# The first block of a four-layer transformer by slices of 256 channels, its modulation as columns computed on TensorE

**Profile.** The page is one execution under the profiler, slowest core; times in us unless marked ns, Lnnn a source line. Parts: engine busy times, 40 slices in busy tenths (PEclk is TensorE's granted clock), DMA queues, the critical chain, the costliest instruction groups (busy, mean ns, idle before and its releaser), DMA issues.

```text
span 2642.1 us, 33396 instructions
## 1 busy us (share of the span) xinstructions
PE 2614.3 (99%) x13499; PEld 2184.4 (83%) x13499; DVE 2027.2 (77%) x2314; ACT 1338.6 (51%) x1514; POOL 0.8 (0%) x6
## 2 busy tenths in 40 slices
PE   7999999999999999999999999999999999999998
PEld 4888877888888877888888899888888889997887
DVE  6878888878777888877877767777787786867844
ACT  3445566544445566544544534555454454456543
POOL 0000000000000000000000000000000000000000
PEclk9999999999999999999999999999999999999999
DMA  8986855777776864688687758548768767774752
GB/s 303 321 283 224 285 202 176 257 272 251 269 272 223 297 235 154 231 279 283 222 289 265 262 195 278 186 140 294 266 212 284 266 228 258 237 239 131 249 199 85
DMA packets 316450, 634.17 MB, mean 240 GB/s; under 512 B 12419, under 2 KB 76099, under 8 KB 316297
## 3 DMA queue, kind: packets, MB, share of 16 engines
q1 hardware_dynamic: 303760, 620.78, 68.4%
q10 hardware_dynamic: 12536, 11.25, 1.5%
HBM read 630.88 MB, written 8.97 MB: 242 GB/s over the span
## 4 chain that ended last, share of the span: by engine, by line
PE 94%; DVE 4%; issue 1%; DMA 1%; ACT 0%; SPq 0%; DVEq 0%; ACTq 0%
PE bank L1581 21%; PE bank L1583 20%; PE bank L1582 20%; PE acc L1581 9%; PE acc L1583 9%; PE acc L1582 8%; PE bank L1719 1%; PE bank L1642 1%; DVE w_both L1048 1%; PE bank L1890 1%; DVE softmax L1283 1%; DMA x<-in_x 1%; PE acc L1812 0%; PE bank L1665 0%; PE acc L1872 0%
## 5 line engine op out<-in xcount | busy, mean ns | idle before, releaser
L1048 DVE TENSOR_TENSOR w_both<-raw,w_both 128x2048 fp32r<-128x2048 f32 x412 | 942.0, 2289 | 413.9 <-ACT w_both L607 413.4
L607 ACT ACTIVATE w_both<-raw 128x2048 fp32r<-128x2048 f32 x412 | 786.7, 1913 | 479.4 <-PE bank L1583 314.3
L1581 PE MATMUL bank<-w_both,h 128*128 128x512 f32 x1888 | 750.5, 398 | 2.0 <-DVE h L1154 2.0
L1583 PE MATMUL bank<-w_both,h 128*128 128x512 f32 x1888 | 736.7, 390 | 0.0
L1582 PE MATMUL bank<-w_both,h 128*128 128x512 f32 x1888 | 735.9, 390 | 0.0
L1581 PEld LDWEIGHTS bank<-w_both,h 128*128 128x128 f32 x1888 | 355.0, 188 | 76.5 <-issue 3.7
L1583 PEld LDWEIGHTS bank<-w_both,h 128*128 128x128 f32 x1888 | 354.8, 188 | 75.3
L1582 PEld LDWEIGHTS bank<-w_both,h 128*128 128x128 f32 x1888 | 355.4, 188 | 70.5 <-issue 1.0
L1092 DVE SCALAR_TENSOR_TENSOR ada_sum<-raw,c_act,ada_sum 128x512 f32<-128x512 f32 x476 | 357.5, 751 | 16.5 <-DMA raw<-in_w_ada_all 2.4
L1581 PE MATMUL acc<-w_both,y 128*128 128x512 f32 x896 | 353.3, 394 | 0.0
L1583 PE MATMUL acc<-w_both,y 128*128 128x512 f32 x896 | 349.4, 390 | 0.0
(11 more groups left out here) (219 smaller groups left out, 2393.9 us busy)
## 6 DMA issues: line engine op xcount, KB each, us to landing
raw<-in_w_ada_all SPq DMA_DIRECT2D x136, 1024.0 KB, 5.2
raw<-in_w_in SPq DMA_DIRECT2D x128, 1024.0 KB, 5.4
raw<-in_ffn_down_all SPq DMA_DIRECT2D x88, 1024.0 KB, 5.1
raw<-in_ffn_gate_all SPq DMA_DIRECT2D x80, 1024.0 KB, 5.1
raw<-in_ffn_up_all SPq DMA_DIRECT2D x80, 1024.0 KB, 5.9
raw<-in_ffn_side_all SPq DMA_DIRECT2D x16, 1024.0 KB, 5.2
raw<-in_w_branch SPq DMA_DIRECT2D x12, 1024.0 KB, 7.1
first_w<-in_w_ada_all SPq DMA_DIRECT2D x8, 1024.0 KB, 14.4
```

Source lines behind the costliest of these rows:

```text
L607: activate(halves_of[n][0], src, ACT.Copy).then_inc(high_ready.sem, 1)
L1048: tensor(halves_of[n][1], raw_of("unit", s, k, 0)[0], halves_of[n][0].bitcast(F32), ALU.subtract).then_inc(low_ready.sem, 1)
L1581: mm(dst, a_h, b_h, start=start, stop=False, skip_group_check=True)
L1583: return mm(dst, a_l, b_h, start=False, stop=True, skip_group_check=True)
```

**Timings so far.**

- median of 3 runs: 2643.68 us (2643.59 to 2643.74)
- the profiled execution, its own time: 2643.91 us, span 2642.1 us
- PE busy: 2614.3 us, 99%
- DVE busy / ACT busy: 2027.2 us, 77% / 1338.6 us, 51%
- chain that ended last: PE 94%, DVE 4%, issue 1%, DMA 1%
- high part of a unit (ACT, L607): 1913 ns mean
- low part of a unit (DVE, L1048): 2289 ns mean
- DMA: 634.17 MB, mean 240 GB/s

**Computes.**

```python
c_act = jax.nn.silu(c)
for l in range(DEPTH):
    mod = (c_act @ w_ada[l] + b_ada[l]).reshape(B, N_MOD, D_MODEL)
    h = modulate(rms_norm(x, norm_gain[l, 0]), mod[:, 0], mod[:, 1])   # h * (1 + scale) + shift
    x = x + 0.5 * mod[:, 2][:, None, :] * swiglu(h, ffn_w_gate[l, 0], ffn_w_up[l, 0], ffn_w_down[l, 0])
    ...
def swiglu(h, w_gate, w_up, w_down):
    return (jax.nn.silu(h @ w_gate) * (h @ w_up)) @ w_down
```

**Patch.** The loads are ordered as x, then four slices, each of one FFN unit (256 channels of gate and up weights, regrouped on the host) and 2 MB of modulation weights (shift and scale for the same 256 channels). TensorE alone forms the modulation: the weight tile is the stationary operand and c one moving column, so shift and scale come out as columns with channels on partitions, 32 such products for a slice. x is only scaled by its norm before it is turned; VectorE then applies shift and scale as per-partition scalars to the turned x, and the gain and bias come as columns too. The first FFN block runs slice by slice, and the products for slice q + 1 stand between the matmuls for tokens 0 to 127 and 128 to 255 of slice q. VectorE sums no modulation weights here.

```diff
+        turned_x = nc.alloc_sbuf_tensor_at("turned_x", [P, 8, S], F32, offset=y_at)
...
+        first_params = shift_all[:, 0:24]
+        first_mod = shift_all[:, 32:48].rearrange("p (q a t) -> p q a t", q=4, a=2)
...
-            if s == 0:
-                k = {1: 2, 2: 1}.get(k, k)
+            if s == 0 and k < 4:
+                return t["ffn_first"][k], 2
...
-        FIRST_AT = (0, D, 512, D + 512)
-        first_bias = [gate_all[0:1, 0:512], temp[0:1, 0:512], gate_all[0:1, 512:1024], temp[0:1, 512:1024]]
-
         def first_acc(q):
-            return acc[:, 512 * q:512 * q + 512]
+            return acc[:, 512 * q:512 * q + 4]
+
+        first_bias = first_params[:, 0:16].rearrange("p (a t) -> p a t", a=2)
...
-                    c0 = FIRST_AT[q]
-                    sp.dma_start(first_w[:, q, 4 * part:4 * part + 4],
-                                 ada_cols[0][:, 4 * part:4 * part + 4, c0:c0 + 512]
+                    sp.dma_start(first_w[:, q, 4 * part:4 * part + 4], t["first_w"][q][:, 4 * part:4 * part + 4]
                                  ).then_inc(first_landed[q][part].sem, 16)
...
-            first_load(0)
-            first_load(1)
             sp.dma_start(x[:, :, :], t["x"].rearrange("b (t p) n -> p (b t) n", p=P)).then_inc(x_landed.sem, 16)
-            load(0)
-            load(1)
-            first_load(2)
-            first_load(3)
+            for q in range(4):
+                load(q)
+                first_load(q)
             for m, (what, s, k, part) in enumerate(items):
-                if m >= 2:
+                if m >= 4:
                     load(m)
...
-                    act.wait_ge(first_done.sem, 2 if k < 4 else 4)
+                    act.wait_ge(first_done.sem, k - 1)
...
-                high(s, 4)
-                silu(0, 1)
-                high(s, 5)
-                high_of_hidden(0, 0)
+                    high(s, 4)
+                    silu(0, 1)
+                    high(s, 5)
+                    high_of_hidden(0, 0)
+                else:
+                    high_of_hidden(0, 0)
+                    silu(0, 1)
...
-            def shift_out(half):
-                act.wait_ge(first_done.sem, 2 * half + 1)
-                activate(shift_all[:, 512 * half:512 * half + 512], first_acc(2 * half), ACT.Copy
-                         ).then_inc(first_shift.sem, 1)
+            def first_highs(q):
+                for tile in (2 * q, 2 * q + 1):
+                    act.wait_ge(first_made.sem, tile + 1)
+                    activate(h_high[:, tile, :], turned_x[:, tile, :], ACT.Copy).then_inc(first_high.sem, 1)
 
             root_table()
             for tt in range(TT):
                 norm(0, tt)
-            shift_out(0)
             high(0, 0)
-            high_of_h(0, 0, 0)
-            high_of_h(0, 1, 0)
-            high(0, 1)
+            for half in range(2):
+                act.wait_ge(h_turned.sem, h_turned.at(0, h_count(0, 1, half)))
+                activate(turned_x[:, 4 * half:4 * half + 4, tokens(1)], fours(turn_bank(0, 1, half)), ACT.Copy
+                         ).then_inc(x_turned_act.sem, 1)
             act.wait_ge(table_ready.sem, 2)
             for layer in range(2):
                 act.dma_start(tables[20 * layer:20 * layer + 8], tok_f[8 * layer:8 * layer + 8, 0:TAB]
                               ).then_inc(tables_stored.sem, 16)
                 act.dma_start(tables[20 * layer + 8:20 * layer + 20],
                               tok_f[12 * layer:12 * layer + 12, 4 * TAB:5 * TAB]).then_inc(tables_stored.sem, 16)
-            shift_out(1)
-            high(0, 2)
-            high_of_h(0, 0, 1)
-            high(0, 3)
-            high_of_h(0, 1, 1)
+            first_highs(0)
+            for q in range(1, 4):
+                high(0, q)
+                first_highs(q)
+            high(0, 4)
+            high(0, 5)
...
-            def first_sum(q, tiles):
-
-                w, to = first_w[:, q], tiles[0]
-                for k in tiles:
-                    if k % 4 == 0:
-                        dve.wait_ge(first_landed[q][k // 4].sem, 16)
-                    if k == to:
-                        ins = nc.vector.tensor_scalar(w[:, k, :], w[:, k, :], c_act[:, 0, k:k + 1], None, ALU.mult)
-                    else:
-                        dve.wait_ge(first_part.sem, first_steps[0])
-                        ins = fused(out=w[:, to, :], in0=w[:, k, :], scalar=c_act[:, 0, k:k + 1], in1=w[:, to, :],
-                                    op0=ALU.mult, op1=ALU.add)
-                    ins.then_inc(first_part.sem, 1)
-                    first_steps[0] += 1
-
...
+            nc.vector.tensor_copy(first_params, acc[:, PARAMS:ROWS])
...
-            nc.vector.tensor_copy(probs_t[:, 0:1024].rearrange("p (k n) -> p k n", k=8),
-                                  c_act[:, 0, :].unsqueeze(2).to_broadcast([P, 8, P])).then_inc(c_spread.sem, 1)
-            def first_scale(half):
-                dve.wait_ge(first_done.sem, 2 * half + 2)
-                g = scale_all[:, 512 * half:512 * half + 512]
-                fused(out=g, in0=first_acc(2 * half + 1), scalar=1.0, in1=g, op0=ALU.add, op1=ALU.mult
-                      ).then_inc(mod_ready.sem, 1)
-                dve.wait_ge(mod_ready.sem, half + 1)
-                dve.wait_ge(first_shift.sem, half + 1)
-
-            first_sum(0, range(8))
-            first_sum(1, range(4, 8))
-            dve.wait_ge(zeros_ready.sem, 2)
-            dve.wait_ge(gain_landed.sem, 16)
-            for tt in range(TT):
-                spread(0, tt)
-            first_scale(0)
-            normed_half(0, 0, 0)
-            normed_half(0, 1, 0)
-            low(0, 0)
-            low_of_h(0, 0, 0)
+            dve.wait_ge(params_ready.sem, 1)
+            linked(nc.vector.tensor_scalar(first_params[:, 8:16], first_params[:, 8:16], 1.0, None, ALU.add))
+
+            def first_slice(q):
+                dve.wait_ge(first_done.sem, q + 1)
+                linked(tensor(first_mod[:, q], first_acc(q).rearrange("p (a t) -> p a t", a=2),
+                              first_bias[:, :, 2 * q:2 * q + 2], ALU.add))
+                linked(tensor(first_mod[:, q, 1, :], first_mod[:, q, 1, :],
+                              first_params[:, 16 + 2 * q:18 + 2 * q], ALU.mult))
+                if q == 0:
+                    dve.wait_ge(x_turned_dve.sem, 2)
+                    dve.wait_ge(x_turned_act.sem, 2)
+                for i in range(2):
+                    tile = turned_x[:, 2 * q + i, :]
+                    nc.vector.tensor_scalar(tile, tile, first_mod[:, q, 1, i:i + 1], first_mod[:, q, 0, i:i + 1],
+                                            ALU.mult, ALU.add).then_inc(first_made.sem, 1)
+                for tile in (2 * q, 2 * q + 1):
+                    dve.wait_ge(first_high.sem, tile + 1)
+                    tensor(h_low[:, tile, :], turned_x[:, tile, :], h_high[:, tile, :].bitcast(F32), ALU.subtract
+                           ).then_inc(first_h.sem, 1)
+
             dve.wait_ge(table_landed.sem, 80)
             nc.vector.tensor_copy(tok_f[0:16, 0:P - 1], tok_f[0:16, P - 1:P].to_broadcast([16, P - 1])
                                   ).then_inc(table_ready.sem, 1)
             dve.wait_ge(params_turned.sem, 2)
             tensor(tok_f[0:24, 4 * TAB:5 * TAB], bank[3][0:24, 0:TAB], tok_f[0:24, 3 * TAB:4 * TAB], ALU.add
                    ).then_inc(table_ready.sem, 1)
-            low_of_h(0, 1, 0)
-            low(0, 1)
-            first_sum(2, range(4, 8))
-            first_sum(3, range(8))
-            first_scale(1)
-            normed_half(0, 0, 1)
-            low(0, 2)
-            low_of_h(0, 0, 1)
-            normed_half(0, 1, 1)
-            low(0, 3)
-            low_of_h(0, 1, 1)
+            dve.wait_ge(zeros_ready.sem, 2)
+            for tt in range(TT):
+                spread(0, tt)
+                for half in range(2):
+                    nc.vector.tensor_scalar(half_of(work, tt, half), half_of(x, tt, half), rstd[:, tt:tt + 1], None,
+                                            ALU.mult).then_inc(normed.sem, 1)
+            for half in range(2):
+                dve.wait_ge(h_turned.sem, h_turned.at(0, h_count(0, 0, half)))
+                nc.vector.tensor_copy(turned_x[:, 4 * half:4 * half + 4, tokens(0)], fours(turn_bank(0, 0, half))
+                                      ).then_inc(x_turned_dve.sem, 1)
+            low(0, 0)
+            first_slice(0)
+            for q in range(1, 4):
+                low(0, q)
+                first_slice(q)
+            low(0, 4, with_sums=False)
+            low(0, 5)
...
+            def first_tile(q, k, c, start):
+
+                for j in range(4):
+                    last = mm(first_acc(q)[:, j:j + 1], first_w[:, q, k, P * j:P * j + P], c, start=start and j == 0,
+                              stop=False, skip_group_check=True)
+                return last
+
             def first_direct(q, tiles):
 
                 for k in tiles:
```

(128 more changed lines are left out.)

**Effect.** Slower: a run takes 1.1% more time than it did.

The changed kernel takes 2671.74 us (median of 4, 2670.38 to 2673.02) against 2643.64 us before on the same chip: ratio 1.0108, 95% interval 1.0091 to 1.0126, so 28 us or 1.1% slower. The range of the prediction ended at 2653 us.

The account below looks back on a forecast made before the run. Bound by its start: weight loads, then TensorE. Matmuls start 9.4 us earlier; product groups add 10.5, half a stage 2, the turn's wait 2 to 3: end 1 us earlier. Placed between that and the 2650 us case: 2644.5 us, range 2637 to 2653.

Parts of the forecast that it names:

- the price of a product: On TensorE, one product estimated as a 128x128 transpose: first slice some 7 us, each later one 3.5 us.
- the end of the stretch: End of the first block, after the hidden turn's twelve matmuls: forecast at 62 us, 1 us earlier than before.
- eight products: The old kernel's eight 512-column products, said to hold the start for 6.18 us together with VectorE's 24 weighted sums.
- The start: Before the first FFN matmul: slice 0 landed near 16 us, matmuls start at 24.6 instead of 34.0, 9.4 us gained.
- The strongest way to the other side: Clock drops after each product group, twelve matmuls at 0.43 us, three times: 7 us more, 2650 us; somewhat under even odds.
- The wait for the hidden turn: After the last slice, two weight splits, a table load and silu make the hidden turn wait 2 to 3 us.
- The load pace: At the start, 8 MB of modulation weights, 4 MB of FFN weights and x come in at about 390 GB/s.

**Why the prediction was wrong.**

Every modulation product shows as two records in the profile; a block is the 32 products (64 records) of one slice; the hidden turn, in which TensorE turns the first hidden activations, ends the stretch that the change touches.

- **Main cause.** The kernel is 28 us slower because the 128 single-column modulation products, which TensorE now makes, cost it 46 us (13.7 ahead of the first FFN matmul, 32.2 in three blocks between FFN matmuls), and because they go with the low clock. The block ahead of the first FFN matmul runs at the pace of 1.2 GHz from end to end, 0.213 us a record; in each of the three others the clock falls from 2.4 to 1.2 GHz, and it stays down for 2.8 to 4.4 us of FFN matmuls behind it. With the same products streaming 128 columns instead of one, the granted clock stayed at 1.00 through these three blocks and the kernel took 2651.9 us: about 20 of the 28 us are the clock. With those wide products and four of eight tiles summed on VectorE again, 96 records less, it took 2642.2 us, level with before: the other 8 us are the number of products.
- **The account of the clock.** Against the wide products, the changed kernel's blocks are 32.2 - 21.2 = 11.0 us longer, its first FFN matmul is 4.6 us later (30.37 against 25.79), and its FFN matmuls take 6.6 us more (1.4 behind the first block, 5.2 behind the three others); the wide kernel waits 1.5 us longer for the hidden turn. That gives 20.8 us at the turn, and 19.8 us in the time.
- **The failed step: the price of a product.** The forecast took the product for a turn of a 128x128 operand, 0.11 us at the high and 0.28 us at the low clock, so 3.5 us for 32, and 10.5 us for the three blocks; they took 32.2 us. That is 21.7 of the 30 us by which the end of the stretch missed the forecast (92.4 us against 62). A turn is one record, a modulation product in float32 two. The records came 0.107 us apart at the high clock (21 in 2.25 us) and 0.213 us at the low one (64 in 13.65 us), so a product costs 0.21 or 0.43 us, and a block is 6.8 to 7.1 us at the high clock at best: half of the 21.7 us are the second record, the other half (11.0 us) the fall of the clock inside the block. The old profile had the sign of it: the timeline there shows eight records for four products of the old kind. The prediction called them eight products. The Trainium skill ("TensorE: Matmul & The Clock Gate", section "LDWEIGHTS (loading the stationary operand)") says that a load's time goes by the number of its columns, columns over 1.2 in ns. An estimate from it is 107 ns for 128 columns, and the spacing of the records at the high clock agrees, 0.107 us for one streamed column and 0.110 us for 128. At the low clock the records are 0.213 us apart, which that formula does not give.
- **The start.** Matmuls were to start at 24.6 us, and started at 30.37. x turned and the landing of slice 0 were placed rightly (the products begin at 14.82 us); the first block took 13.65 us and not 7 (32 products at the forecast's own 0.28 us would have been 9.0 us). Of the 9.4 us to be gained there 3.7 were.
- **The strongest way to the other side was named, and was the right mechanism in too small a size.** It was that single-column products leave the array nearly idle, so that the clock drops after each block, for 7 us. The FFN matmuls behind the three blocks did cost 5.2 us. Left out was that the clock drops inside the block, so that the products too pay double: 11.0 us more; and that it does not rise in the first one: 4.6 us at the first FFN matmul. That the single column is what does it is shown by the products of 128 columns; that an idle array is the reason is not shown by any run.
- **The wait for the hidden turn** was right in kind: from the end of the last block to the turn 8.9 us pass (60.9 to 69.7 us with wide products), and TensorE waits 1.8 us of them. In the changed kernel slow FFN matmuls filled that time, and only 0.33 us of wait was left.
- **The load pace** held: with one eighth of the products the last slice's products begin with the landing at 38 us, and the kernel takes 2635.9 us, 7.4 us less than before. So the order by slices itself is no loss; the other 28 products of each slice cost 35.8 us.
- **What stays open.** Putting the products between the FFN matmuls took 2680.2 us, with 21 us between its executions. The fastest, 2669.8 us, is the one whose trace is kept, and its clock is low for 24.4 us and then high for most of the time. If an execution stayed at the low pace from the first product (15.2 us) to the hidden turn, 256 records at 0.213 us, a wait of 1.9 us and 90 FFN matmuls at 0.43 us would put the turn near 110 us instead of 87.35: an estimate from this trace, and close to the 21 us. No trace of a slower execution is left to show it.

**What to carry to other kernels.**

Count a product by its records (two for each float32 product here, one for each FFN matmul of rounded parts), and price it by the weight load when few columns stream: making the weight tile the stationary operand costs a full load for each 128x128 piece, and streaming a single column saves nothing over streaming 128. A block of such products in the middle of dense matmuls is a clock risk for itself and for what follows; widening the streamed operand, at no cost in records, kept the full clock in those blocks and was worth 20 us. An engine with slack (VectorE, 77% busy before) that sums tiles ahead of TensorE takes records out of those blocks: with half of the tiles summed there, the single-column kernel took 2651.1 instead of 2671.7 us, although its clock still fell in every block. And read the pace beside the clock row: at the start of a trace the row showed 1.00 where matmuls ran at half pace.

**What the runs showed of the hardware.**

- The granted clock fell from 1.00 to 0.50 inside each of three blocks of single-column products, a fifth to a third of the way in, while the records show PE and PEld busy without a gap. The Trainium skill ("TensorE: Matmul & The Clock Gate", section "What's actually happening") says that the clock follows how busy the engine has been. The trace agrees only if busy is not what the records call busy: in the same place products of 128 columns, just as many records, kept it at 1.00.
- The row of the granted clock showed 1.00 from 10 us up to the first fall at 37 us, although 64 records took 13.65 us there (0.213 us each) and the FFN matmuls behind them started 0.43 us apart until 33.5 us, the paces that go with 0.50 later in the trace.
- With single-column products between FFN matmuls, four or eight after every three matmuls, the clock stayed at 0.50 for 24.4 us, and rose only at the end of a stretch of nine FFN matmuls without products between (48.96 to 52.94 us). Once up, it stayed at 1.00 through the same mixture from 54 to 62 us, and fell near 63.4 us in the second group of eight products. So the same mixture held either level.
- A record with one streamed column and one with 128 cost the same at the high clock, 0.107 and 0.110 us; and a block of eight in front of a 512-column matmul took its full 0.8 us, so such loads did not hide.
